# The sample's rotary queries behind the first two turns of prompt attention, and one wait per bank

## The diff under test

On TensorE the sixteen products of `qdr` move from ahead of scores 0 to behind scores 1. The one wait for all units becomes four: ahead of scores 0 for what ScalarE takes up to `vv1`, ahead of scores 1 for the rest of what ScalarE takes, in turn 2 (ahead of transposition 0) for what VectorE takes up to `krn`, and in turn 3 (ahead of values 0) for the rest. On VectorE the multiplication into `qrep` moves behind the division of turn 0, which stands in turn 1.

```diff
--- before.py
+++ after.py
@@ -874,10 +874,11 @@
             take("krn")
             v.tensor_copy(k.krn[:], bank("krn")[:, 0, 0:128].rearrange("p (i n) -> p i n", i=4)).then_inc(k.b_kr, 1)
             taken(v.tensor_copy(k.krs[0:HS], bank("krn")[0:HS, 1, 0:64].rearrange("p (i n) -> p i n", i=2)))
-            take("qdr")
-            i = v.tensor_tensor(k.qrep[:, 4].rearrange("p b (n t) -> p b n t", n=NH), bank("qdr")[:, 0, 0:256].rearrange("p (n b t) -> p b n t", n=NH, t=DS),
-                                k.rq[:, 4:36].rearrange("p (b t) -> p b t", t=DS)[:, :, None, :].broadcast_to([P, DB, NH, DS]), ALU.mult)
-            taken(i)
+            def sample_queries():
+                take("qdr")
+                i = v.tensor_tensor(k.qrep[:, 4].rearrange("p b (n t) -> p b n t", n=NH), bank("qdr")[:, 0, 0:256].rearrange("p (n b t) -> p b n t", n=NH, t=DS),
+                                    k.rq[:, 4:36].rearrange("p (b t) -> p b t", t=DS)[:, :, None, :].broadcast_to([P, DB, NH, DS]), ALU.mult)
+                taken(i)
 
             def divide(i):
                 dve.wait_ge(*due(k, k.c_exp, 2 * i + 2))
@@ -935,6 +936,8 @@
                 v.tensor_scalar(k.nm[:, i, :], k.mx[:, i, :], k.nrq[:, i // 4:i // 4 + 1], None, ALU.mult).then_inc(k.c_m, 1)
                 if i >= 1:
                     divide(i - 1)
+                if i == 1:
+                    sample_queries()
                 if i % 4 == 3 and i >= 7:
                     block_keep(i // 4 - 1)
                 if 10 <= i < 14:
@@ -1081,15 +1084,15 @@
             for h in range(2):
                 t = m.transpose(bank("krn")[0:HS, 1, h * 32:(h + 1) * 32], k.krp[0:32, h, HP:HN], k.ident[0:32, 0:32])
             made(t)
-            buffer("qdr")
             pe.wait_ge(*due(k, k.b_qr, 2))
-            for h in range(NH):
-                t = m.matmul(bank("qdr")[:, 0, h * 32:(h + 1) * 32], k.sel[:, (h % 4) * P:(h % 4 + 1) * P], k.qrs[:, h // 4], start=True, stop=True)
-            made(t)
-
-            pe.wait_ge(*due(k, k.b_A, b_taken("A", len(B_UNITS))))
-            pe.wait_ge(*due(k, k.b_D, b_taken("D", len(B_UNITS))))
             pe.wait_ge(*due(k, k.b_kk, 2))
+            pe.wait_ge(*due(k, k.b_A, b_taken("A", B_AT["vv1"] + 1)))
+
+            def sample_queries():
+                buffer("qdr")
+                for h in range(NH):
+                    t = m.matmul(bank("qdr")[:, 0, h * 32:(h + 1) * 32], k.sel[:, (h % 4) * P:(h % 4 + 1) * P], k.qrs[:, h // 4], start=True, stop=True)
+                made(t)
 
             def scores(i):
                 qb, pair = i // 4, i % 4
@@ -1170,8 +1173,16 @@
                 m.transpose(ps[:, MISC, 0:P], k.outs[:, h, :], k.ident[:]).then_inc(k.d_ft, 1)
 
             for i in range(TURNS + 3):
+                if i == 1:
+                    pe.wait_ge(*due(k, k.b_A, b_taken("A", len(B_UNITS))))
                 if i < TURNS:
                     scores(i)
+                if i == 1:
+                    sample_queries()
+                if i == 2:
+                    pe.wait_ge(*due(k, k.b_D, b_taken("D", B_AT["krn"] + 1)))
+                if i == 3:
+                    pe.wait_ge(*due(k, k.b_D, b_taken("D", len(B_UNITS))))
                 if 0 <= i - 3:
                     values(i - 3)
                 if 0 <= i - 2 < TURNS:
```

## What the kernel has to compute

```python
q = (rms_norm(u_qa, q_norm_g) @ w_uq).reshape(bsz, t_len, N_HEADS, QK_NOPE + QK_ROPE)
q_nope, q_rope = q[..., :QK_NOPE], rope(q[..., QK_NOPE:], pos)
ckv = rms_norm(u_kva, kv_norm_g)
krope = rope(u_kr, pos)
q_lat = jnp.einsum('bthn,chn->bthc', q_nope, w_uk)
...
s = jnp.einsum('bthc,blc->bhtl', ql, ckv) + jnp.einsum('bthr,blr->bhtl', qr, krope)
s = jnp.where(qp[:, None] >= k_pos[None, :], s * scale, -1e30)
p = jax.nn.softmax(s, axis=-1)
out = jnp.einsum('bhtl,blc->bthc', p, ckv)
```

## Baseline

| | |
|---|---|
| median of 3 runs | 1833.64 us (1830.59 to 1836.62) |
| profiled execution, its own time | 1849.81 us |
| its span | 1848.0 us |
| TensorE busy | 1703.6 us (92%) |
| VectorE busy | 914.1 us (49%) |
| ScalarE busy | 450.6 us (24%) |
| GpSimd busy | 323.0 us (17%) |

### Its profile

The page is one execution under the profiler, slowest core; times in us unless marked ns, Lnnn a source line. Parts: engine busy times, 40 slices in busy tenths (PEclk is TensorE's granted clock), DMA queues, the critical chain, the costliest instruction groups (busy, mean ns, idle before and its releaser), DMA issues. The chain is left out here.

```text
span 1848.0 us, 27202 instructions
## 1 busy us (share of the span) xinstructions
PE 1703.6 (92%) x10936; PEld 1127.5 (61%) x10936; DVE 914.1 (49%) x1869; ACT 450.6 (24%) x961; POOL 323.0 (17%) x327
## 2 busy tenths in 40 slices
PE   7999978999999999999799998889999999899980
PEld 6877646888887453333388766568888864533330
DVE  4676876555554351111529678665455435411117
ACT  0125612222222121111410364122222211211111
POOL 0002220300000002364000121221000014124625
PEclk9999988999999989999999988899999999899995
DMA  9203354232232668994750232633223344799964
GB/s 279 67 9 116 101 186 148 67 92 88 61 109 99 245 271 321 417 412 185 250 157 1 83 88 71 224 103 92 86 63 91 120 159 174 284 410 414 416 272 153
DMA packets 138400, 322.60 MB, mean 175 GB/s; under 512 B 33838, under 2 KB 96036, under 8 KB 117732
## 3 DMA queue, kind: packets, MB, share of 16 engines
q1 hardware_dynamic: 103270, 204.45, 31.0%
q0 software_dynamic: 33504, 114.61, 16.9%
q10 hardware_dynamic: 1502, 1.80, 0.3%
HBM read 360.20 MB, written 29.48 MB: 211 GB/s over the span
## 5 line engine op out<-in xcount | busy, mean ns | idle before, releaser
L1283 PE MATMUL ps<-space 128*128 128x272 f32 x1316 | 323.1, 394 | 0.4
L1283 PEld LDWEIGHTS ps<-space 128*128 128x128 f32 x1316 | 248.1, 190 | 59.7 <-ACT space L1433 9.8
L1864 PE MATMUL ps<-space,xT 128*64 128x512 f32 x864 | 228.1, 599 | 0.0
L472 PE MATMUL ps<-xT,space 128*128 128x272 f32 (+1 forms) x960 | 223.6, 396 | 0.2 <-DMA space<-in_w_in 0.2
L472 PEld LDWEIGHTS ps<-xT,space 128*128 128x128 f32 (+1 forms) x960 | 182.7, 191 | 40.7 <-DMA space<-in_w_in 0.6
L2125 DVE SCALAR_TENSOR_TENSOR space<-space,ps 128x256 f32<-128x256 f32 x32 | 21.5, 672 | 272.9 <-ACT space L1966 272.9
L1283 PE MATMUL ps<-xT,space 128*128 128x272 f32 x512 | 129.2, 396 | 0.0
L1864 PEld LDWEIGHTS ps<-space,xT 128*64 128x64 f32 x864 | 70.0, 138 | 92.2 <-issue 90.0
L1777 PE MATMUL ps<-space 128*128 128x512 f32 x256 | 114.2, 606 | 5.3 <-PEq L245 5.3
L1886 PE MATMUL ps<-space 128*64 128x512 f32 x512 | 115.4, 592 | 1.5 <-DVE space L2131 1.5
L1283 PEld LDWEIGHTS ps<-xT,space 128*128 128x128 f32 x512 | 98.5, 192 | 20.8
(11 more groups left out here) (413 smaller groups left out, 2350.7 us busy)
## 6 DMA issues: line engine op xcount, KB each, us to landing
space<-in_w_in SPq DMA_DIRECT2D x44, 1024.0 KB, 5.6
space<-in_exp_w_down SPq DMA_DIRECT2D x32, 1024.0 KB, 12.4
space<-in_exp_w_gate SPq DMA_DIRECT2D x30, 1024.0 KB, 10.5
space<-in_exp_w_up SPq DMA_DIRECT2D x30, 1024.0 KB, 12.5
space<-in_w_o SPq DMA_DIRECT2D x8, 1024.0 KB, 6.4
space<-x_rows SPq DMA_DIRECT2D x16, 512.0 KB, 6.0
space<-y_rows SPq DMA_DIRECT2D x16, 512.0 KB, 7.3
space<-in_p_attn SPq DMA_DIRECT2D x8, 512.0 KB, 6.4
```

What stands on the lines that cost most here:

```text
L472: t = nc.tensor.matmul(ps[0:m, 2 * (n % 4) + h, 0:HN], w[:, f, c * P:c * P + m], k.xT[:, f, h, :], start=(f == 0), stop=(f == KD - 1))
L1283: t = m.matmul(out, w[:, f, :], x[:, f, :], start=(first and f == 0), stop=(f == tiles - 1), skip_group_check=True)
L1864: i = m.matmul(ps[r, 6 + t % 2, :], k.xgT[:, t % 2, f, r], gate_up_of(g)[:, f], start=(f == 0), stop=(f == KD - 1), skip_group_check=True)
```

## Expected

TensorE was taken to bound the turns; an Exp 2.35 us earlier, less 0.3 and 0 to 0.2 us, was taken as 2 x 2.1 = 4.2 us off 1833.64: 1829.4 us, range 1825.5 to 1834.

## Measured

Faster: a run takes 0.53% less time than it did.

| | before | after |
|---|---|---|
| median | 1835.86 us (20 runs, 1830.08 to 1841.66) | 1826.18 us (20 runs, 1818.15 to 1833.40) |
| ratio | | 0.9947, 95% interval 0.9936 to 0.9958 |
| profiled execution, its own time | 1849.81 us | 1824.63 us |
| its span | 1848.0 us | 1822.8 us |
| TensorE busy | 1703.6 us (92%) | 1676.3 us (92%) |

The kernel is faster by 0.53%, which is 9.7 us of 1835.86 (7.7 to 11.7). The spans differ by far more, 25.2 us: the profiled execution of before took 1849.81 us, longer than any of its 20 timed ones. So the two traces are compared stage by stage here and not by their spans.

What follows compares the result with a forecast made beforehand.

Steps and rivals of the forecast that it cites:

- Step 1: Start of each layer's prompt turns: nothing there reads the rotary queries, so the first Exp comes 2.35 us earlier.
- Step 2: Around turn 2: moved products on TensorE cost 0.3 us, VectorE's moved multiplication ahead of the mask 0 to 0.2 us more.
- Step 3: Turns and behind: denser start lowers the granted clock of 0.85 by one hundredth, adding 1.4 us, about 1835 us; slower 0.06.
- Step 4: Turns behind the start: a chain with TensorE busy 54.30 of 58.00 us, so the lead carries to the cached keys.

## Review

### Why the prediction was right in direction and half the size

**Main cause.** Most of the gain is TensorE's clock: 6.9 of the 11.6 us by which the prompt turns of the two layers got shorter, the other 4.7 us being their earlier start. In the kernel before, TensorE stood idle for 0.56 and 1.83 us at the start of the prompt turns of each layer, and was then granted 0.50, which is 1.2 GHz, for about 13.8 us of them (17 us in one layer of a second profile). The change fills or removes these waits, and the turns run at 1.00, 2.4 GHz, in both layers. The run that shows it: the kernel before, with its order and waits untouched and only eight useless products of 128 columns put into the idle time of each layer, took 1822.17 us, ratio 0.9939 (0.9916 to 0.9962), as fast as the changed kernel (1826.18 us, 0.9947, 0.9936 to 0.9958). A second pair says the same: the move alone left an idle 0.96 us and had a ratio of 0.9988; with three useless products in it the ratio was 0.9947 (0.9930 to 0.9964).

**The time.** Forecast were 1829.4 us in a range of 1825.5 to 1834, within 0.3% as the likeliest case; measured were 1826.18 us, faster by 0.53%. The forecast gain was 4.2 us and the measured one 9.7 us (7.7 to 11.7). The chance of a gain above 0.3% had been put at 0.3. The range was forecast from a median of 1833.64 us for the kernel before, which over 20 runs is 1835.86. From 1833.64 us the range reached down to a gain of 8.1 us; the measured gain is larger, and the time lies in the range only because the kernel before was 2.2 us slower than taken. That part is luck.

**Step 1, nothing reads the rotary queries early and the turns can start sooner: right.** The first Exp was forecast 2.35 us earlier by layer. Counted from the end of the last transposition of the rotary keys, which both kernels do just ahead of this place, it came 4.38 us later before and 2.03 us later after, which is 2.35 us; layer 1 has the same two distances. ScalarE's load of its function table stayed hidden: it ended at 172.78 and the Exp began at 172.81.

**Step 2, the moved products cost 0.3 us and the moved multiplication up to 0.2 us: the first too dear, the second right.** The products (eight, in sixteen records) ran from 172.08 to 173.95, and turn 2's scores began at 173.85, 1.04 us behind the first Exp as in the kernel before: they cost nothing. The multiplication stands ahead of turn 2's mask on VectorE, which came 1.96 us behind the first Exp; in the kernel with useless products, where the multiplication is done ahead of the turns, it came 1.79 us behind it, so this costs about 0.16 us a layer. The sum itself was off by little: 2.35 - 0.3 - 0.0 to 0.2 us is 1.85 to 2.05 us a layer, and 2.1 was taken, so 4.2 us should have read 3.7 to 4.1.

**Step 3, the clock: this is the step that failed.** It stood only as the way to a slower kernel: "if the denser start brings it one hundredth lower". The sign was wrong. The denser start kept the clock at 1.00, and the term that was missing from the sum is 3.4 us a layer: from the first Exp to the last values it was 48.68 us before and 45.30 us after in layer 0, and 48.64 and 45.13 us in layer 1. With 2 x 2.35 us for the start that gives 11.6 us, and the two turn stretches became 11.6 us shorter. The mean clock of 0.85 over the turns was read as a state of the stage; it was one stretch at 0.50 right behind the idle time, and 1.00 from then to the end of the turns. The clock in windows of 5 us shows it.

The Trainium skill, "TensorE: Matmul & The Clock Gate", section "What's actually happening", says that the throttled state is the default and that activity releases it, with levels of 1.2 and 2.4 GHz. By that rule taking idle time away could not cost clock, and the traces agree: 0.87 in the turns with idle stretches of 0.56 and 1.83 us, 1.00 where the longest is 0.37 us.

**Step 4, TensorE is the chain of the turns, so the lead is carried on: half right.** In the first turns at the full clock VectorE is busy 4.75 to 4.82 of every 5 us and TensorE now and then waits for it; at the half clock TensorE alone bounds them (5.00 of 5.00, VectorE 3.66). The lead does reach the end of the turns: they took 94.5 us in sum against 99.2 in the kernel with useless products and the late start, a difference of 4.7 us, and the first Exp of that kernel came 2.50 and 2.34 us later. Whether it reaches the end of the program isn't shown. That late kernel was no slower as a whole: its stages with cached keys took 166.6 us against 173.5 in the changed one, at a clock of 0.88 against 0.84. With one profile of each this may be chance or a giving back by the clock there; the whole times, with intervals of 2 to 4 us to either side, can't tell. The kernel with the early start and only one of the eight spread products took 1827.96 us, a gain of 5.7 us (2.4 to 9.0), where the clock accounts for 2.0 of the 6.7 us by which its turns are shorter than before; that speaks for the lead, but the kernel also does less work. This stays open.

**The split of the waits and the move need each other.** The split alone had 0.9993 (0.9975 to 1.0011), since the idle 1.83 us ahead of turn 2 stayed; the move alone 0.9988 (0.9974 to 1.0002), since 0.96 us ahead of turn 0 were left. Both left the clock's fall in both layers (0.87 to 0.90 in the turns). Only together, or with useless products in place of one of them, does the gain come.

### What to carry to other kernels

Read the granted clock in windows of a few microseconds right behind every place where TensorE waits, before you cost that wait: a wait of one or two microseconds can be paid for again in the stage behind it, here 2.35 us of start and 3.4 us of clock. Work that must be done anyway and that nothing needs soon belongs into such a wait; with none at hand, a few products that nothing reads, in a free bank, test in one run whether the wait costs clock. A mean clock below 1.00 over a stage says nothing of where it was lost.

### What the runs showed of the hardware that was not expected

- A single idle stretch of 0.96 us on TensorE, in otherwise dense work (the kernel with the move alone), was followed by a fall to 0.50 that lasted as long (about 13.5 us, 2 x 0.13 x 52) as behind idle stretches of 0.56 and 1.83 us. The Trainium skill, "TensorE: Matmul & The Clock Gate", section "A second HAM failure mode: psum-queue depth-cycling", tells of a kernel whose clock swings between the two levels by short idle times between groups of products; these traces agree, with idle time of 0.96 us.
- The falls are not a fixed price for an idle stretch. With 1.46 us idle the turns had a mean clock of 0.90 in one layer and 0.93 in the other; with 0.48 us (one layer of the kernel with eight useless products) 1.00; with 0.41 us (one layer of the move with its wait filled) 0.93; with 0.37 us (the changed kernel) 1.00 in both. The unchanged kernel had a fall of 13.8 us in one profile and 17 us in another, in the same layer. And in layer 0 of the kernel with eight useless products the clock fell to 0.50 for 3.4 us although TensorE had been busy for 4.49 of 4.53 us around the start of the fall, while an idle 0.56 us a little later was followed by none. So idle time is not all that decides; filling it shortened the falls in each of the two pairs, and what starts one isn't settled here.
- Half the clock for 13.8 us cost 3.4 us and not 6.9. This fits VectorE, which at the full clock is busy 4.75 of 5 us in the same turns and leaves TensorE little to win; no run tests this reading by itself.
